# One panel's low weights on GpSimd, a group's scores between a value panel's token halves, and two evictions moved

### What does this kernel compute?

```python
def mixer_ab(h, w_in, lb, hg_norm, w_out):
    proj = h @ w_in
    qa, ka, va, qb, fb, ib, gb = split(proj)
    o_a = stick_breaking_attention(qa, ka, va)
    o_b = rmsnorm(hgrn2(qb, fb, ib, lb), hg_norm) * silu(gb)
    return concatenate([o_a, o_b]) @ w_out

def mixer_c(h, w_in, q_norm, k_norm, sinks, rel_bias, w_out):
    q, k, v = split(h @ w_in)
    q, k = rmsnorm(q, q_norm), rmsnorm(k, k_norm)
    # 16 heads in 4 groups, each over a window of 128 keys
    logits = where(band, q @ k.T * scale + bias, -inf)
    m = maximum(max(logits), sink)
    e = exp(logits - m)
    o = (e / (sum(e) + exp(sink - m))) @ v
    return o @ w_out

def memory_cross_attention(q, mem_n, w_mem_kv):
    mk, mv = split(mem_n @ w_mem_kv)
    return softmax(q @ mk.T * scale) @ mv
```

### Which lines change?

Five edits. The low part of the first memory key panel (`mk`) is computed by GpSimd, in four pieces of 512 columns, and no longer by VectorE. The second memory value panel (`mv+1`) is run in two parts: its first token half ahead of the scores of sliding group 1, its second where the whole panel was. The product of the last `ka` panel goes to bank 4 and no longer to bank 7. The split of panel `wo` is taken apart: ScalarE's high part stays where it was, VectorE's low part comes after the eviction of panel `mk+1` in VectorE's order. The steps `first_half`, `split_hi` and `split_lo` are new names for these; in the last two edits of the diff the first is in the walk of ScalarE, the second in that of VectorE.

```diff
-            out.extend([("sw_logits", 1), ("sw_max", 1), ("sw_scale", 0)])
+            out.extend([("first_half", mv + 1), ("sw_logits", 1), ("sw_max", 1), ("sw_scale", 0)])
...
-            out.extend([("sw_logits", 3), ("sw_copy", 1), ("sw_max", 3), ("sw_scale", 2), ("split", wo)])
-            out.extend([("panel", mk + 1), ("sw_out", 1), ("split", wo + 1), ("sw_weights", 2), ("sw_exp", 3), ("panel_head", wo), ("sw_copy", 2)])
+            out.extend([("sw_logits", 3), ("sw_copy", 1), ("sw_max", 3), ("sw_scale", 2), ("split_hi", wo)])
+            out.extend([("panel", mk + 1), ("split_lo", wo), ("sw_out", 1), ("split", wo + 1), ("sw_weights", 2), ("sw_exp", 3), ("panel_head", wo), ("sw_copy", 2)])
...
-POOL_SPLITS = (FIRST["wo0"] + 1,)
+BEGUN = {step[1] for step in SCHEDULE if step[0] == "first_half"}
+POOL_SPLITS = (FIRST["wo0"] + 1, FIRST["mk"])
...
         def pb(n):
 
+            if n == last_of("ka"):
+                return 4
             return 6 + PANELS[n][1] if PANELS[n][0] == "mk" else 4 + n % 4
...
-            def panel(n):
+            def panel(n, tokens=None):
...
-                pe.wait_ge(*at(("lo_piece", n, 0) if pieces > 1 else ("lo", n)))
+                if tokens != (1,):
+                    pe.wait_ge(*at(("lo_piece", n, 0) if pieces > 1 else ("lo", n)))
...
-                    for t in range(TT):
+                    for t in tokens or range(TT):
...
-                mm.then_inc(*mark("product", ("pe", n)))
+                if tokens != (0,):
+                    mm.then_inc(*mark("product", ("pe", n)))
...
-                if kind == "panel_head" or kind == "panel" and args[0] not in HEADS:
-                    panel(args[0])
+                if kind == "first_half":
+                    panel(args[0], (0,))
+                elif kind == "panel_head" or kind == "panel" and args[0] not in HEADS:
+                    panel(args[0], (1,) if args[0] in BEGUN else None)
...
-                elif kind == "split":
+                elif kind in ("split", "split_hi"):
...
-                elif kind == "split":
+                elif kind in ("split", "split_lo"):
```

### What does the profiler show before the change?

The page is one execution under the profiler, slowest core; times in us unless marked ns, Lnnn a source line. Parts: engine busy times, 40 slices in busy tenths (PEclk is TensorE's granted clock), DMA queues, the critical chain, the costliest instruction groups (busy, mean ns, idle before and its releaser), DMA issues.

```text
span 946.5 us, 15442 instructions
## 1 busy us (share of the span) xinstructions
PE 930.6 (98%) x6186; PEld 858.0 (91%) x6186; DVE 670.5 (71%) x950; ACT 574.0 (61%) x807; POOL 141.6 (15%) x129
## 2 busy tenths in 40 slices
PE   8999999999999999999999999999999999999997
PEld 8988889999988888788999998888988999988886
DVE  5796578898964677787798986457664576874654
ACT  6957757666644676785766665357564566454443
POOL 5202203333320000000134341001000000000010
PEclk9999999999999999999999999999999999999999
DMA  9654267776576555336776755556645554555551
GB/s 297 224 181 146 75 179 191 192 207 184 212 248 242 181 185 178 134 96 172 205 204 184 206 194 203 197 178 218 223 134 179 178 178 134 179 196 204 200 176 48
DMA packets 159511, 173.66 MB, mean 183 GB/s; under 512 B 4110, under 2 KB 120320, under 8 KB 159440
## 3 DMA queue, kind: packets, MB, share of 16 engines
q1 hardware_dynamic: 157104, 167.00, 55.7%
q0 software_dynamic: 2160, 5.41, 1.7%
q10 hardware_dynamic: 176, 0.27, 0.1%
HBM read 171.59 MB, written 1.07 MB: 182 GB/s over the span
## 4 chain that ended last, share of the span: by engine, by line
PE 84%; DVE 6%; ACT 5%; issue 3%; DMA 1%; POOL 1%; POOLq 0%; ACTq 0%; DVEq 0%
PE bank L936 30%; PE bank L911 29%; PE bank L969 16%; ACT w_hi L1284 2%; DVE w_lo L1627 2%; PE bank L957 2%; PE bank L999 1%; PE bank L1073 1%; DMA w_raw<-in_ab_w_in 1%; PE bank L1019 1%; DVE x_lo L1641 1%; ACT le L1402 1%; ACT L1402 0%; PE bank L1119 0%; DVE small L1945 0%
## 5 line engine op out<-in xcount | busy, mean ns | idle before, releaser
L1627 DVE TENSOR_TENSOR w_lo<-w_raw,w_hi 128x2048 fp32r<-128x2048 f32 x154 | 351.9, 2289 | 174.8 <-ACT w_hi L1284 174.5
L1284 ACT ACTIVATE w_hi<-w_raw 128x2048 fp32r<-128x2048 f32 x155 | 296.8, 1919 | 214.2 <-PE bank L936 91.8
L936 PE MATMUL bank<-x_hi,w_hi 128*128 128x256 f32 x720 | 200.2, 278 | 0.4 <-DVE w_lo L1633 0.2
L936 PE MATMUL bank<-x_lo,w_hi 128*128 128x256 f32 x720 | 198.0, 275 | 0.0
L936 PE MATMUL bank<-x_hi,w_lo 128*128 128x256 f32 x720 | 198.0, 275 | 0.0
L936 PEld LDWEIGHTS bank<-x_hi,w_hi 128*128 128x128 f32 x720 | 138.2, 192 | 1.9 <-DVE w_lo L1633 0.7
L936 PEld LDWEIGHTS bank<-x_lo,w_hi 128*128 128x128 f32 x720 | 138.2, 192 | 0.1
L936 PEld LDWEIGHTS bank<-x_hi,w_lo 128*128 128x128 f32 x720 | 138.2, 192 | 0.0
L911 PE MATMUL bank<-w_hi,x_hi 128*128 128x512 f32 x352 | 136.8, 389 | 1.4 <-DVE kaT L1790 1.0
L911 PE MATMUL bank<-w_lo,x_hi 128*128 128x512 f32 x352 | 134.0, 381 | 0.0
L911 PE MATMUL bank<-w_hi,x_lo 128*128 128x512 f32 x352 | 133.9, 380 | 0.0
(11 more groups left out here) (355 smaller groups left out, 1454.3 us busy)
## 6 DMA issues: line engine op xcount, KB each, us to landing
w_raw<-in_ffn_up SPq DMA_DIRECT2D x88, 512.0 KB, 5.1
w_raw<-in_w_in SPq DMA_DIRECT2D x35, 1024.0 KB, 5.2
w_raw<-in_ffn_down SPq DMA_DIRECT2D x22, 1024.0 KB, 4.9
w_raw<-in_ab_w_in SPq DMA_DIRECT2D x13, 1024.0 KB, 5.8
w_raw<-in_ple_gate SPq DMA_DIRECT2D x8, 1024.0 KB, 5.0
w_raw<-in_c_w_in SPq DMA_DIRECT2D x6, 1024.0 KB, 5.1
w_raw<-in_ab_w_out SPq DMA_DIRECT2D x4, 1024.0 KB, 5.1
w_raw<-in_w_mem_kv SPq DMA_DIRECT2D x4, 1024.0 KB, 5.5
```

Source lines behind the costliest of these rows:

```text
L936: mm = pe.matmul(bank[b][:, c * 256:c * 256 + 256].rearrange("p (b h) -> p b h", h=2), wv[w][:, k, c * P:(c + 1) * P], x[:, k, :].rearrang ...
L1284: act.activation(w_hi(n), raw[n % RAW][:, :], ACT.Copy).then_inc(*mark("weights_hi", ("hi", n)))
L1627: dve.tensor_tensor(w_lo(n), raw[n % RAW][:, :], plain(w_hi(n)), ALU.subtract).then_inc(*mark("weights_lo", ("lo", n)))
```

### How long did it take before?

| what | value |
|---|---|
| median time, 3 runs | 949.35 us (947.13 to 950.6) |
| span of the profiled execution | 946.5 us |
| TensorE matmul busy | 930.6 us (98%) |
| VectorE busy | 670.5 us (71%) |
| ScalarE busy | 574.0 us (61%) |
| GpSimd busy | 141.6 us (15%) |
| mean granted TensorE clock | 0.997 |

### What was expected?

TensorE, busy for 98% of the span, was taken to bound the kernel, so only its waits could be won. The terms 1.0 + 2.7 + 0.7 = 4.4 us gave 944.9 us, range 942.3 to 948.0 us.

### Did it help?

Run time stayed within half a per cent, up by 0.19%.

The changed kernel takes 949.96 us (median of 20 runs, 949.04 to 951.68), the kernel before 948.21 us (20 runs). The ratio is 1.0019, with a 95% interval of 1.0012 to 1.0025: 0.19% slower, where 0.5% faster was forecast.

A forecast was written before the change was run, and what follows sets the result against it.

The forecast's parts named there:

- The bank of the last ka product: Second half of panel ib: waits 1.0 us in bank 7 for the last ka panel's eviction; bank 4 removes it.
- the later low weights of wo: Group 2's transposes wait 0.8 us for mk+1's eviction, behind wo's low weights; swapping the two counted as 0.7 us.
- takes those weights: Sliding stage: GpSimd computes mk's low weights, which occupy VectorE 2.29 us before group 0's maxima; mk needed over 10 us later.
- 5.35 us for GpSimd's earlier panel: Time GpSimd took for an earlier panel of mk's size, cited for moving mk's low weights there.
- The strongest way to a loss: TensorE idles, its clock falls, and GpSimd slows VectorE's maxima: only bank and eviction pay, 2 to 3 us lost, some 950.5 us.
- an idle TensorE with a falling clock: Part of the loss case: group 0's transposes and the new wait behind mv idle TensorE until its clock falls there.
- the half panel that was to fill a gap: Sliding stage: half of mv+1 runs on TensorE in the gap before group 1's scores; part of the 2.7 us.
- The gain of 2.7 us for the sliding stage: GpSimd taking mk's low weights plus half of mv+1 ahead of group 1's scores: 3.2 us gross, about 2.7 us kept.
- the 1.7 us wait: Sliding stage: group 1's scores wait 1.7 us for group 0's maxima, which start late behind mk's low weights on VectorE.
- 3.2 us: Sliding stage's gross gain: the 1.7 us wait plus about 1.5 us of clock lost in the 4 us behind it.
- the 4.4 us of the forecast: Whole change: 1.0 (ka bank) + 2.7 (sliding stage) + 0.7 (wo's low weights), expected to reach the end.

### Why was the prediction wrong?

The main cause of the outcome: GpSimd's subtraction for mk holds up VectorE. With that one part put back on VectorE the kernel took 946.0 us where the kernel before took 949.28 (ratio 0.9976), and with it left on GpSimd in 16 short pieces 944.98 us (0.9957); as changed it is at 1.0019. The price of that part, worked out from ratios, is 1.0019 - 0.9976 = 0.43%, about 4 us, which is more than the rest of the change wins.

The bank of the last ka product (forecast: 1.0 us) and the later low weights of wo (0.7 us) were right in kind, and if anything undersized. Both waits are gone in the trace, and the two edits alone gave a ratio of 0.9971 (0.9960 to 0.9982), that is 1.7 to 3.8 us against the 1.7 us of the forecast. Their single sizes are not shown: with the old bank kept and only mk's low weights moved to GpSimd, the wait for ka was 0.3 us, so its 1.0 us is not the same in every kernel or execution.

The step that failed is that GpSimd "takes those weights" at no cost, with only the need for mk more than 10 us later looked at. Its own deadline was met; what counts is what VectorE does meanwhile. GpSimd starts when mk's high weights are done, at 383.39 us, and there VectorE is in a chain of tiny instructions on two operands in SBUF. Each waited for a GpSimd piece: 1.15 to 1.21 us in place of 0.17, four in a row, 4.0 us of waiting on TensorE. With pieces a quarter as long each took 0.32 to 0.39 us and TensorE waited 1.2 us, so it is a wait for the instruction in hand and not a shared rate.

The Trainium skill says this in "SBUF — State Buffer": by the section "Who interferes with whom", a VectorE instruction with two SBUF inputs contends with a GpSimd instruction that reads SBUF, and by the section "SBUF: two separate sides", whoever comes second waits for the whole instruction of the other. The traces agree, with 1.15 to 1.21 us for the long pieces and 0.32 to 0.39 us for the short ones. In the section "Who interferes with whom" of "SBUF — State Buffer" the Trainium skill also has it that a VectorE instruction with at most one SBUF input does not contend with GpSimd, outside its two-port modes. The maxima, with one operand in PSUM, agree (0.28 us with and without GpSimd). But one SBUF input alone is no safe sign: a 128x8 multiplication of one SBUF tile by a constant took 0.39 us beside the short pieces and 0.17 us after them; no trace shows the mode that it ran in.

The trace of the kernel before had the sign, in both directions. In its feed-forward stage GpSimd's product of the same shape takes 2.05 us where VectorE's subtraction of low weights runs, and 0.73 us where it does not (the timeline of the kernel before):

```profile
259.60 2.29 DVE L1627 TENSOR_TENSOR w_lo<-w_raw,w_hi 128x2048 fp32r<-128x2048 f32 x1
...
260.42 2.05 POOL L731 TENSOR_TENSOR gf<-sgate,cc 128x256 f32<-128x256 f32 x1 [3.30 <-ACT sgate L1317]
...
263.86 0.41 DVE L1640 TENSOR_TENSOR g_lo<-gf,g_hi 128x256 fp32r<-128x256 f32 x1
264.46 0.73 POOL L731 TENSOR_TENSOR gf<-sgate,cc 128x256 f32<-128x256 f32 x1 [1.99 <-ACT sgate L1317]
264.72 0.75 DVE L1640 TENSOR_TENSOR g_lo<-gf,g_hi 128x256 fp32r<-128x256 f32 x1 [0.46 <-ACT g_hi L1321]
```

The long product ends at 262.47 (260.42 + 2.05), 0.58 us after the subtraction (259.60 + 2.29 = 261.89). And VectorE's own subtraction of 128x256 takes 0.75 us where it starts beside GpSimd's product, in place of 0.41 us. The prediction used 5.35 us for GpSimd's earlier panel without asking which VectorE work ran beside it: there it was, but for the first half microsecond, sums with one operand in PSUM, which took 0.55 to 0.56 us each beside GpSimd and 0.55 us after it.

The strongest way to a loss, as the prediction had it, named GpSimd slowing VectorE, but beside the maxima, which the runs show untouched, and put the 950.5 us of that case outside its range. It also named an idle TensorE with a falling clock; that came, through the wait for the queries. In the profile of the result the clock was granted at 0.60 and 0.55 in the two stretches from 388 to 396 us, and the half panel that was to fill a gap took 4.8 us there, against 2.8 us with mk's low weights back on VectorE and the clock at 1.00; in a second profile of the same kernel the two stretches show 0.64 and 0.94, so the size of this part changes from one execution to the next. Without the half panel the wait of 4.0 us is still there and the kernel still shows no gain (ratio 1.0006 against 1.0016 on one chip, intervals overlapping), so it is not the main cause, though seven of the ten runs without it are faster than all ten with it, and it may add some 1 us.

The gain of 2.7 us for the sliding stage was oversized too where the half panel was to bring it. With mk on VectorE it removes the 1.7 us wait and the fall of the clock, but TensorE then waits 2.1 us for group 0's scaling and 0.7 us for mv; the kernel with it (0.9976) is not faster than that without (0.9971). The forecast had seen this wait and took 0.5 us off 3.2 us for it. With GpSimd's short pieces the whole change comes to 0.9957, some 4.1 us (2.5 to 5.6) and near the 4.4 us of the forecast; which part brings the rest there was not taken apart.

Not settled: GpSimd's part costs about 3.3 us when added to the bank and the eviction (0.9971 to 1.0006), but only 0.8 us when added to the kernel before (1.0008, interval 0.9998 to 1.0018). In the latter it also takes away the old wait of 1.7 us for the maxima, but so it does in the former, and one trace of each kernel, with a fall of the clock that differs between executions, does not tell why the two differ. Part of it may lie in the comparison: the runs with GpSimd's part and without it, beside bank and eviction, were taken on two chips, on which the kernel before had medians of 947.94 and 949.28 us, and their own medians differ by 2.3 us (948.32 and 946.03).

### What carries over to other kernels?

Work that goes to GpSimd is not off the path because GpSimd is idle and its deadline far: look which VectorE instructions run in its time, and whether they work out of SBUF alone, with two operands there above all. A chain of tiny ones is the worst neighbour, since each can lose a whole GpSimd piece; short pieces, or a start beside work that reads PSUM, can make the same offload cheap. The first was run (0.9957 against 1.0019); the second is only suggested by the maxima and by GpSimd's earlier panel. And a wait that is taken from one engine often only moves to the next step of the chain: price the wait behind it before counting the gain.

### What did the runs show of the hardware that was not expected?

The price per VectorE instruction followed the length of the GpSimd instruction and not the VectorE one: 16 columns took 1.15 to 1.21 us beside GpSimd pieces of 512 columns and 0.32 to 0.39 us beside pieces of 128. In the chain of tiny instructions exactly one got through at each end of a piece: the four long pieces end at 384.70, 385.95, 387.16 and 388.38 us, and the four held-up instructions at 384.74, 385.98, 387.20 and 388.43 us.

The length of the clock's fall differs between executions of one kernel. Of the 20 runs of the changed kernel, the five with a mean granted clock of 0.994 lie at 950.4 to 951.7 us, the fifteen with 0.996 to 0.998 at 949.0 to 950.5 us: medians 950.83 and 949.72. The first profiled execution, with 0.994, is one of the slower ones. A second profile of the same kernel has a mean clock of 0.997, and this in the same two stretches (length; busy time of TensorE, its weight loads, VectorE, ScalarE and GpSimd; granted clock, DMA share, GB/s):

```profile
388.00:392.00 4.00, 2.40 (x10) 2.35 (x11) 3.90 (x21) 1.11 (x2) 0.13 (x1) 0.64 0.62 205
392.00:396.00 4.00, 4.00 (x27) 3.18 (x26) 0.60 (x5) 3.97 (x13) 0.00 (x0) 0.94 0.15 57
```

The wait ahead of it is the same (4.1 and 4.0 us), yet the clock came back some 3 matmuls into the half panel, where in the first profile it took 9. A difference of 1 us between two single profiles of this kernel says nothing about a change.
